# Two-layer attention and mixture-of-experts trunk: the experts' weights loaded in pairs of units

**Profiler page.** One profiled execution on the slowest core, in us unless ns is written; L12 is line 12 of the kernel. 1 busy time (PEld: TensorE's weight loads), 2 busy tenths in 40 slices (PEclk: granted clock), 3 DMA queues, 4 the chain that ended last, 5 costly groups with the idle time before them and its releaser, 6 DMA issues.

```text
span 1995.2 us, 30643 instructions
## 1 busy us (share of the span) xinstructions
PE 1875.1 (94%) x9018; PEld 1512.8 (76%) x9018; DVE 1588.7 (80%) x2242; ACT 1433.5 (72%) x2279; POOL 85.4 (4%) x86
## 2 busy tenths in 40 slices
PE   7999999997999999999899999999889999999997
PEld 6887888886777777777678878888777777777775
DVE  5556777658999898989874667775689999989897
ACT  5464666446899888889665557664569988889894
POOL 0000000001000000000000000000010000001000
PEclk9999999997999999999999999999889999999999
DMA  7554444556999999999846444445579999999995
GB/s 275 204 189 151 151 151 169 190 211 244 397 404 405 414 399 409 388 396 422 336 178 232 148 166 155 165 148 209 213 278 387 416 408 417 406 402 394 401 411 228
DMA packets 82861, 582.08 MB, mean 292 GB/s; under 512 B 11663, under 2 KB 11919, under 8 KB 13167
## 3 DMA queue, kind: packets, MB, share of 16 engines
q1 hardware_dynamic: 75600, 542.01, 69.8%
q0 software_dynamic: 7168, 38.94, 5.6%
HBM read 575.91 MB, written 29.36 MB: 303 GB/s over the span
## 4 chain that ended last, share of the span: by engine, by line
PE 60%; DMA 16%; issue 8%; ACT 7%; DVE 7%; ACTq 0%; DVEq 0%; SPq 0%
PE bank L851 11%; PE bank L853 11%; PE bank L852 11%; DMA proj<-in_expert_units 9%; DMA raw<-in_expert_units 7%; PE bank L1007 4%; PE bank L1009 4%; PE bank L1023 3%; PE bank L1025 3%; PE bank L1024 3%; ACT wh L573 3%; DVE wl L1202 2%; PE bank L998 2%; DVE xl L1202 1%; ACT rows L784 1%
## 5 line engine op out<-in xcount | busy, mean ns | idle before, releaser
L1194 DVE TENSOR_TENSOR wl<-raw,wh 128x1024 fp32r<-128x1024 f32 x256 | 310.3, 1223 | 226.0 <-ACT wh L564 225.8
L564 ACT ACTIVATE wh<-raw 128x1024 fp32r<-128x1024 f32 x256 | 269.1, 1056 | 262.9 <-PE bank L853 260.7
L851 PE MATMUL bank<-wh,xh 128*128 128x512 f32 x1024 | 415.2, 406 | 2.6 <-DVE wl L1194 2.5
L853 PE MATMUL bank<-wh,xl 128*128 128x512 f32 x1024 | 401.9, 393 | 0.0
L852 PE MATMUL bank<-wl,xh 128*128 128x512 f32 x1024 | 400.3, 391 | 0.0
L1202 DVE TENSOR_TENSOR wl<-raw,wh 128x1024 fp32r<-128x1024 f32 x256 | 302.8, 1220 | 32.9 <-ACT wh L573 31.8
L1202 DVE TENSOR_TENSOR wl<-proj,wh 128x1024 fp32r<-128x1024 f32 x256 | 303.1, 1220 | 28.3 <-ACT wh L573 27.1
L573 ACT ACTIVATE wh<-raw 128x1024 fp32r<-128x1024 f32 x256 | 261.5, 1052 | 54.7 <-PE bank L1025 22.2
L573 ACT ACTIVATE wh<-proj 128x1024 fp32r<-128x1024 f32 x256 | 261.6, 1051 | 47.4 <-PE bank L1025 20.9
L1007 PE MATMUL bank<-wh,xh 128*128 128x512 f32 x648 | 271.6, 419 | 4.5 <-DVE xh L1643 3.0
L1009 PE MATMUL bank<-wl,xh 128*128 128x512 f32 x648 | 263.1, 406 | 0.0
(11 more groups left out here) (245 smaller groups left out, 2712.0 us busy)
## 6 DMA issues: line engine op xcount, KB each, us to landing
raw<-in_expert_units SPq DMA_DIRECT2D x192, 1024.0 KB
proj<-in_expert_units SPq DMA_DIRECT2D x192, 1024.0 KB
raw<-in_in_units SPq DMA_DIRECT2D x96, 1024.0 KB
raw<-in_out_units SPq DMA_DIRECT2D x32, 1024.0 KB
expert_rows<-rows POOLq DMA_DIRECT2D x4, 1024.0 KB, 4.5
proj<-picks POOLq DMA_DIRECT2D x4, 1024.0 KB, 7.9
x<-in_x SPq DMA_DIRECT2D x2, 1024.0 KB, 6.8
wide<-in_norms POOLq DMA_DIRECT2D x2, 1024.0 KB, 5.0
```

Source lines behind the costliest of these rows:

```text
L564: act_(wh[:, h % CUT, :], ring[j][:, h % 2 * HALF:(h % 2 + 1) * HALF], ACT.Copy)\
L851: mm(out, xh[:, at, tok], rh, start=start, stop=False)
L853: return mm(out, xl[:, at, tok], rh, start=False, stop=stop)
L1194: v.tensor_tensor(wl[:, h % CUT, :], ring[(first + h // 2) % slots][:, h % 2 * HALF:(h % 2 + 1) * HALF], wh[:, h % CUT, :].bitcast(F32), A ...
```

**Starting point.**

| | before |
|---|---|
| time, median of 3 runs | 1999.18 us (1997.66 to 2003.93) |
| profiled execution: time, span | 1997.22 us, 1995.2 us |
| busy share of the span | PE 94%, PEld 76%, DVE 80%, ACT 72%, POOL 4% |
| loads of expert weights | 192 into `raw` and 192 into `proj`, 1024 KB each |
| SyncE's queue (q1) | 75600 packets, 542.01 MB, 69.8% of 16 engines |
| GpSimd's queue (q0) | 7168 packets, 38.94 MB, 5.6% |
| all packets | 82861, of which 11663 under 512 B |
| chain that ended last | PE 60%, DMA 16%, issue 8%, ACT 7%, DVE 7% |

**Task.**

```python
def moe_ffn(h, w_router, router_bias, wg, wu, wd):
    ...
    hg = jnp.einsum('nd,edf->nef', t, wg)
    hu = jnp.einsum('nd,edf->nef', t, wu)
    act = jax.nn.silu(hg) * hu * combine[:, :, None].astype(t.dtype)
    out = jnp.einsum('nef,efd->nd', act, wd)
...
    for l in range(DEPTH):
        ...
        x = x + mixed @ w_out[l]
        x = x + moe_ffn(rms_norm(x, ffn_norm[l]), w_router, router_bias, w_gate[l], w_up[l], w_down[l])
```

**Change tried.** The host lays the experts' units out in pairs, so that a partition's 16 KB of two units are contiguous. The ring's eight places become four pairs, each loaded by one transfer of 2 MB. A pair is loaded when both of its places are free, and ScalarE waits once for a pair, on the semaphore of its even place. The loads of attention's weights stay single. The store of picked rows at a layer's end waits for the semaphores of pairs 4 and 6 instead of units 5 and 7.

```diff
 FIXED = {
-    "raw_landed5": (0, 2 * NE * EXP_UNITS), "raw_landed7": (0, 2 * NE * EXP_UNITS), ...
+    "raw_landed4": (0, 2 * NE * EXP_UNITS), "raw_landed6": (0, 2 * NE * EXP_UNITS), ...
...
         ring = [raw[:, j, :] for j in range(RAW)] + [spare[:, j * UNIT:(j + 1) * UNIT] for j in range(DEEP - RAW)]
+        twin = [raw[:, j:j + 2, :].rearrange("p a n -> p (a n)") for j in range(0, RAW, 2)] + \
+               [spare[:, j * UNIT:(j + 2) * UNIT] for j in range(0, DEEP - RAW, 2)]
...
-            def load(units, at, slots=RAW, behind=RAW):
-                for j in range(slots):
-
-                    e.wait_ge(S["lo_ready"], t_.due("lo_ready", 2) + 2 * (DEEP - (behind if j < RAW else slots)))
-                    e.dma_start(ring[j], units[bass.ds(at + j, 1)].rearrange("o p n -> (o p) n"))\
+            def load(units, at):
+                for j in range(RAW):
+
+                    e.wait_ge(S["lo_ready"], t_.due("lo_ready", 2) + 2 * (DEEP - RAW))
+                    e.dma_start(ring[j], units[bass.ds(at + j, 1)].rearrange("o p n -> (o p) n"))\
+                        .then_inc(S[f"raw_landed{j}"], 16)
+
+            def load_pairs(at, behind=RAW):
+                for j in range(0, DEEP, 2):
+
+                    e.wait_ge(S["lo_ready"], t_.due("lo_ready", 4) + 2 * (DEEP - (behind if j < RAW else DEEP)))
+                    e.dma_start(twin[j // 2], expert_units[bass.ds(at + j // 2, 1)].rearrange("o p n -> (o p) n"))\
                         .then_inc(S[f"raw_landed{j}"], 16)
...
-                    load(expert_units, layer * (NE * EXP_UNITS), DEEP)
+                    load_pairs(layer * (NE * EXP_UNITS // 2))
                     with t_.loop(e.Fori(1, NE * EXP_UNITS // DEEP)) as i:
-                        load(expert_units, layer * (NE * EXP_UNITS) + i * DEEP, DEEP, DEEP)
+                        load_pairs(layer * (NE * EXP_UNITS // 2) + i * (DEEP // 2), DEEP)
...
-                            slot = f"raw_landed{DEEP - 3 + k}"
+                            slot = f"raw_landed{DEEP - 4 + k}"
...
                 j = (at + h // 2) % DEEP
-                if h % 2 == 0:
+                if h % 2 == 0 and j % 2 == 0:
                     e.wait_ge(S[f"raw_landed{j}"], t_.due(f"raw_landed{j}", 16))
...
+    def in_pairs(units):
+
+        units = units.reshape(-1, 2, P, UNIT)
+        return units.transpose(0, 2, 1, 3).reshape(-1, P, 2 * UNIT)
...
-        by_columns(w_out[:, head_rows]).reshape(-1, P, UNIT), experts.reshape(-1, P, UNIT),
+        by_columns(w_out[:, head_rows]).reshape(-1, P, UNIT), in_pairs(experts),
```

More of the change, by code:

```diff
@@ L188 @@
     "gain_landed": (16, 0), "small_landed": (32, 0), "rows_stored": (16 * NT, 0),
-    "raw_landed5": (0, 2 * NE * EXP_UNITS), "raw_landed7": (0, 2 * NE * EXP_UNITS), "picks_filled": (32, 0), "picks_landed0": (0, 16 * NT), "picks_landed1": (0, 16 * NT), "last_out": (0, 4),
+    "raw_landed4": (0, 2 * NE * EXP_UNITS), "raw_landed6": (0, 2 * NE * EXP_UNITS), "picks_filled": (32, 0), "picks_landed0": (0, 16 * NT), "picks_landed1": (0, 16 * NT), "last_out": (0, 4),
     "joined": (0, 4), "x_ready": (2 * NT, 0), "x_cols": (4, 4), "sq_ready": (HA + HC, 0), "gains_ready": (1, 0), "rows_squared": (2, 0),
@@ L413, in trunk @@
             "out_ready out_free proj_free "
-            "act_done dve_done fence").split() + [k for k in FIXED if k not in ("cut_free", "block_out", "raw_landed5", "raw_landed7")]}
+            "act_done dve_done fence").split() + [k for k in FIXED if k not in ("cut_free", "block_out", "raw_landed4", "raw_landed6")]}
         for i in range(DEEP):
```

**Forecast.** Transfers, though full, were taken to only just set the pace, with PE, VectorE and ScalarE close behind. A better rate (-12 us) plus the last pairs (+4 us) gave -8 us: 1991 us, range 1972 to 2012.

**Effect.** New time over old: 1.0053, so slower.

The kernel became slower: 2010.3 us (median of 15) against 1999.0 us (median of 15), a ratio of 1.0053 with a 95% interval of 1.0039 to 1.0066. The profiled execution took 2015.59 us, the slowest of the changed kernel's 15 runs (2002.51 to 2015.59), and the one of the kernel before 1997.22 us, so the two traces differ by more than the medians do.

The account below looks back on a forecast made before the run.

Parts of the forecast that it names:

- The step that failed first: Both expert stages: transfers move more bytes per second, 1 to 2% of roughly 1000 us, about 12 us reaching the end.
- The prediction's bound on what faster transfers could give back: ScalarE's waits for transfers in both layers' expert stages, 37.7 us, are the most that faster transfers can give back.
- the coarse ring: Expert stages: pairs are usable only when both units landed, refilled only when both are consumed; about 4 us lost.
- the last pair: End of each layer: the last pair comes as one, its first unit up to 2.6 us later; about 4 us for two.
- The middle: Mid-stage: the queue, 17.25 us from issue to landing, some six and a half units under way, absorbs the pairs' coarseness.
- The way to the other side: Rate stays 408 GB/s, ring runs dry 0.5 us for 30 experts, plus two ends: 20 us more, 2019 us; slower 0.24.

**Why the prediction was wrong.**

The prediction was 1991 us, 8 us faster; the change measured 0.53% slower (1.0039 to 1.0066), 2010.3 us against 1999.0. **The main cause is that the experts' weights are handled in pairs; the 16 KB pieces are not the cause.** Pairs of 2 MB that arrive in the old 8 KB pieces were as slow: 0.68% (0.55 to 0.80%). Each half of this coarse handling costs by itself, with single 1 MB transfers: touching a unit only when its pair has landed costs 0.40% (0.25 to 0.56%), starting a transfer only when both places are free 0.21% (0.07 to 0.34%). Their sum, 0.61%, covers the change.

**The step that failed first: that the transfer engines would then move 1 to 2% more bytes per second, worth 12 us.** The prediction itself said that no row showed a better rate, and no run shows one. The transfer engines spent 1393 us on the 542 MB of SyncE's queue before (69.8% of 1995.2 us) and 1392 us after (69.1% of 2013.8 us), with 75600 and 47952 packets. In the stretch of 520 to 700 us the rate was 408 GB/s both times. No gain was measured; as pieces of 16 KB were 0.15 and 0.19% ahead of pieces of 8 KB in two pairs of otherwise equal kernels, with overlapping intervals, a gain of 3 to 4 us is possible but not shown. The Trainium skill's page "DMA: Bandwidth & Descriptors", section "Measured", gives 341 GB/s for a transfer of 1 MB and 425 for one of 16 MB, both issued from GpSimd, and asks for 1 MB or more. In this kernel, where SyncE issues and several 1 MB transfers are under way at once, 408 GB/s were there already, and 2 MB added nothing. (The prediction's bound on what faster transfers could give back, ScalarE's 37.7 us of waits, leaves out 2.8 us ahead of the copies `xl`; nothing came to hang on it.)

**The step that was mis-sized: the coarse ring, put at 4 us for the last pair of two layers.** All of it together took 0.68%, or 13.6 us, in 8 KB pieces. Three places of it were looked at by themselves. Their prices, 4.2, 5.2 and 7.4 us, add up to more than the 11.3 us that the change lost, so they are not shares of one sum:

- The first refill was left out of the sum. The ring is full when a stage begins, and no weights are under way until a place comes free. The first refill came 9.96 us after ScalarE's first cut, and with pairs 12.17 us after it. In a kernel that only starts its single transfers in twos it came 12.18 us after, and that kernel lost 4.2 us, as much as 2.2 us in each of two stages. That it lost them there is not shown: its two stages were 1.2 and 0.8 us longer in the trace.
- The last pair was seen, and its size was near: from the last landing to the last cut 2.6 us more in each stage, 5.2 us where 4 were forecast. With the last filling of the ring single and all else in pairs, the kernel was still 0.39% slower than before (0.27 to 0.52%).
- The middle was taken to absorb the pairs, and by the measured times it did not. With the first four refills and the last filling single and all the rest in pairs, 0.37% (0.21 to 0.52%), or 7.4 us, remained, beside 0.48% (0.29 to 0.66%) for the whole change on the same chip.

**The argument for the middle was right for one half.** That the queue absorbs the pairs was read off 17.25 us from issue to landing. For the later start it holds: with one place fewer from the fifth refill on, a kernel of single transfers took as long as before, 0.9999 (0.9986 to 1.0013), although it had as few bytes under way as the change (5.4 and 5.6 MB, against 6.4 before). So what the middle lost is put down to the later landing: a deep queue keeps the transfer engines at work, but it does not give ScalarE the unit that lies landed while its partner is still on the way. The traces support this only in part. In the first stage ScalarE's waits for transfers between 684 and 948 us were 14.3 us before and 18.3 after, and the rate in that stretch fell from 404 to 393 GB/s; but this is the change's slowest run, and over the whole second stage the waits did not grow (18.1 us before, 18.2 after). The kernel that only touched its units in twos kept 404 GB/s in that stretch, and of the 7.1 us that its two stages became longer, 6.4 lay behind the last landing. The Trainium skill's page "Perfetto Trace Analysis", section "DMA Optimizations", says that splitting transfers may let some of them start sooner, and names transfer engines that are generally idle as the case for it. Here the smaller transfers were the better ones at a DMA share of 1.01.

**The way to the other side was named.** The rate staying at 408 GB/s, a ring that runs dry once per expert and the two ends were the prediction's strongest counter, at 2019 us. The rate and the ends came out so, at a little over half the size in all: 11.3 us instead of 20. That the ring ran dry once per expert no run shows.

**What stays open.** How a later landing in the middle becomes lost time in a stage whose transfer engines are busy is argued from the waits, not shown; a kernel that has the later landing in the middle alone was not run. How the loss divides between the ends and the middle is known only to about 0.15% of the time, the width of the intervals. With the last filling and only the first refills single, 0.25% (0.07 to 0.44%) remained, which fits with either. In the change's own trace the late refills and last pairs make up 9.7 of the 16.3 us by which its stages became longer, yet mending both ends gave back only 0.11% by the ratios (0.48 to 0.37%, with overlapping intervals).

TensorE's clock may carry a part of the loss, and no run separates it. The granted clock was 0.969 of full speed in the profiled execution before and 0.965 in the changed one; over the runs it was 0.967 on average for the change and 0.968 to 0.970 for the kernel before. Between the ends of the two stages TensorE spent 41 us at its lower level (1.2 GHz) before and 55 us after, and every one of these falls came with an idle stretch of TensorE of 1.4 to 3.9 us. Whether the falls add to the loss or only follow the waits is open. The kernel that only touched its units in twos lost its 0.40% with 41 us at the lower level there, as before, so in it the falls within the stages are not the cause.

**What to carry to other kernels.**

In this kernel transfers of 8 KB per partition filled the transfer engines already (408 GB/s, a DMA share of 1.01). A larger transfer had nothing to give, and it made every wait on the ring as coarse as itself. In a like case count both sides of that: the first refill of a full ring, the last landing, and every landing on which the consumer waits, not only the number of transfers saved. A term that no row shows, such as a better rate, should not carry the sign of a forecast.

**What the runs showed of the hardware that was not expected.**

- A transfer reports its landing by 16 additions to its semaphore, as many as there are transfer engines, and they lie far apart. For the 1 MB transfers started at 710 to 940 us before, the last of these additions came on average 10.7 us after the first (worked out from the trace's landings), four times the 2.6 us that a unit takes at 408 GB/s. With pairs of 2 MB (712 to 948 us) it was 6.5 us, and with single transfers in seven places 7.6 us.
- Pieces of 8 KB and of 16 KB took the engines the same time per byte: 1393 and 1392 us for SyncE's 542 MB, of which the experts' weights are 403.
- A pause of the transfer engines at the head of a stage was put off but not undone by one finer filling of the ring: with the first refills single, 246 GB/s instead of 228 in the first 40 us were followed by 352 instead of 386 in the next 33.
- One more fall of TensorE's clock can be read off as time, and as far as these traces show it comes by luck. The attention between the stages is the same work in all eleven traces, and in its middle all of them leave TensorE without work for 1.0 and then 1.6 us. In eight the granted clock fell behind this from its upper level (2.4 GHz) to its lower (1.2 GHz), and the attention took 457.0 to 457.5 us, and 459.1 in the one trace with a second fall; in three it did not fall, and the attention took 454.4 to 454.6 us.
